# Decoder layer: the next group's mean and deviation of x spread over partitions through DRAM

### Which function is being tuned?

```python
D_MODEL = 1024
BATCH = 8
SEQ = 2048
LN_EPS = 1e-5
D_FF = 4 * D_MODEL
...
def layer_norm(x, g, b):
    xf = x.astype(jnp.float32)
    mu = jnp.mean(xf, axis=-1, keepdims=True)
    var = jnp.mean(jnp.square(xf - mu), axis=-1, keepdims=True)
    return ((xf - mu) * lax.rsqrt(var + LN_EPS) * g + b).astype(x.dtype)
...
def reference(x, positions, ln_in_g, ln_in_b, w_in, ...):
    cos, sin = rope_tables(positions)
    h = layer_norm(x, ln_in_g, ln_in_b)
    for l in range(DEPTH):                      # DEPTH = 1
        mix = token_mixer(h, cos, sin, ...)     # gated linear attention + latent attention, merged by gates
        h = layer_norm(DEEPNORM_ALPHA * h + mix, ln1_g[l], ln1_b[l])
        ff = jnp.square(jax.nn.relu(h @ w_ff1[l])) @ w_ff2[l]
        h = layer_norm(DEEPNORM_ALPHA * h + ff, ln2_g[l], ln2_b[l])
    return h
```

### Which lines change?

The mean and the reciprocal deviation of the next group's tokens no longer pass through TensorE. SP stores each of them (512 values of 4 bytes, one per token, from 128 partitions by 4 columns of `LST`) to a table in DRAM, waits for both stores, and reads each back with a DMA that repeats the row on all 128 partitions, into `XIN[:, 2]` and `XIN[:, 3]`. `x_normalise` reads these in SBUF instead of two PSUM banks. ACT's two small operations for the reciprocal deviation move from the first tile of the second half to the last tile of the first. The diagonals, the two fp32 products and their two PSUM tiles are gone. In SP's program the stores stand behind the fetch of x and, in group 0, behind the wait for the rotary tables.

```diff
--- before.py
+++ after.py
@@ -268,9 +268,6 @@
             for q in range(4):
                 for jl in range(4):
                     T.ring(('f1', g, hf, q, jl), 'F', F)
-                if (hf, q) == (1, 0) and g + 1 < NG:
-                    T.tile(('xmean', g + 1), 6)
-                    T.tile(('xrstd', g + 1), 7)
             for c in range(8):
                 if hf == 0 or g + 1 < NG:
                     T.ring(('f2', g, hf, c, 0), 'FC'[1 - hf], (F, C)[1 - hf])
@@ -293,6 +290,7 @@
     cst_d = nc.dram_tensor("cst", [P, 256], F32, kind="ExternalInput").ap()
     out_d = nc.dram_tensor("out", [D, SEQ], F32, kind="ExternalOutput").ap()
     h_d = nc.dram_tensor("h_spill", [D, SEQ], F32).ap()
+    moments_d = nc.dram_tensor("x_moments", [2, TG], F32).ap()
     rope_d = nc.dram_tensor("rope_tables", [3, P, TG], F32).ap()
 
     with ExitStack() as st:
@@ -316,7 +314,6 @@
         MU = MU2[:, 0, :]
         SEL = sb("SEL", [P, 4, 128], BF16)
         ONES = sb("ONES", [P, 128], BF16)
-        ONESF = sb("ONESF", [P, 128], F32)
         PV = sb("PV", [P, NPV], F32)
         WA2 = sb("WA2", [P, 128], F32)
         A4 = sb("A4", [P, TG], F32)
@@ -346,7 +343,8 @@
         act_step, dve_step = sem("act_step"), sem("dve_step")
         setup = sem("constants_made")
         x_var, x_rstd, x_norm = sem("x_var"), sem("x_rstd"), sem("x_norm")
-        xt_in, x_diag, h_made = sem("x_features_in"), sem("x_diagonals_ready"), sem("h_fp32_ready")
+        xt_in, h_made = sem("x_features_in"), sem("h_fp32_ready")
+        moments_kept, moments_in = sem("x_moments_kept"), sem("x_moments_in")
         h_ready = sem("h_bf16_ready")
         cos_made = sem("cos_made")
         angle, sin_raw, absang = sem("angle"), sem("sin_raw"), sem("abs_angle")
@@ -417,7 +415,7 @@
 
         def x_normal(g, c):
 
-            return (x_norm, 4 + 7 * (g - 1) + c + 1) if c < 7 else T.done('xrstd', g)
+            return x_norm, 4 + 8 * (g - 1) + c + 1
 
         def r_slot(c):
             return XIN[:, c % 4, :] if c % 4 < 2 else TMP[:, c % 4, :]
@@ -496,13 +494,6 @@
                         ins = e.transpose(T[key][:, tt * P:(tt + 1) * P], XA[:, tt, c * P:(c + 1) * P], IDENT)
                         if tt == 3:
                             ins.then_inc(T.fills(*key), 1)
-
-            def x_moments(g):
-
-                pe.wait_ge(x_diag, g)
-                for i, key in enumerate((('xmean', g), ('xrstd', g))):
-                    claim(*key)
-                    e.matmul(T[key], ONESF[:, :], XIN[:, 2 + i, :], start=True, stop=True).then_inc(T.fills(*key), 1)
 
             def gate_tile(kind, g, c):
                 wG, sG, nG = weights(f"{'BGM' if kind == 'mg' else 'BGG'}{c // 4}", g)
@@ -786,8 +777,6 @@
                         for jl in range(4):
                             if hf or q * 4 + jl >= 6:
                                 proj(('f1', g, hf, q, jl), wv, jl * 128, rb)
-                        if (hf, q) == (1, 0) and g + 1 < NG:
-                            x_moments(g + 1)
                     for a, cols in enumerate(parts(g, 2) if hf and g == NG - 1 else []):
 
                         for c in range(8):
@@ -1081,7 +1070,7 @@
                         act.wait_ge(*T.full('f1', g, hf, j // 4, j % 4))
                         act.wait_ge(ff_h, i - 3 if i % 32 >= 4 else 0)
                         e.activation(TMP[:, j % 4, :], T[('f1', g, hf, j // 4, j % 4)], AF.Relu).then_inc(T.empties('f1', g, hf, j // 4, j % 4), 1)
-                        if hf == 1 and j == 0 and g + 1 < NG:
+                        if hf == 0 and j == 15 and g + 1 < NG:
                             x_rstds(g + 1)
                         if hf == 0 and j == 6 and g == 0:
                             rope_sines(1, TMP[:, 4, :], TMP[:, 6, :])
@@ -1107,33 +1096,18 @@
                 dve.wait_ge(x_in[tt], 16 * (g + 1))
                 if g:
                     dve.wait_ge(x_norm, 4)
-                    dve.wait_ge(x_diag, g - 1)
+                    dve.wait_ge(moments_kept, 32 * (g - 1))
                     dve.wait_ge(x_rstd, g + 3)
                 dve.step(e.bn_stats(LST[:, tt, 0:6], xt[:, 0:512]))
                 n = dve.step(e.bn_stats(LST[:, tt, 6:12], xt[:, 512:1024]))
                 dve.wait_step(n)
                 e.bn_aggr(LST[:, tt, 12:14], LST[:, tt, 0:12]).then_inc(x_var, 1)
 
-            def x_diagonals(g):
-
-                dve.wait_ge(x_rstd, g + 3 + 1)
-                dve.wait_ge(x_var, 4 * g + 4)
-                for i in range(2):
-                    for tt in range(4):
-                        ins = e.tensor_scalar(XIN[:, 2 + i, tt * P:(tt + 1) * P], IDENT, LST[:, tt, 12 + 2 * i:13 + 2 * i], None, ALU.mult)
-                ins.then_inc(x_diag, 1)
-
             def x_normalise(g, c):
                 dve.wait_ge(xt_in, 64 * g)
-                dve.wait_ge(*T.full('xmean', g))
-                ins = e.tensor_tensor(XF[:, c, :], XF[:, c, :], T[('xmean', g)], ALU.subtract)
-                if c == 7:
-                    ins.then_inc(T.empties('xmean', g), 1)
-                    dve.wait_ge(*T.done('xmean', g))
-                else:
-                    dve.wait_step(dve.step(ins))
-                dve.wait_ge(*T.full('xrstd', g))
-                e.tensor_tensor(XF[:, c, :], XF[:, c, :], T[('xrstd', g)], ALU.mult).then_inc(x_norm if c < 7 else T.empties('xrstd', g), 1)
+                dve.wait_ge(moments_in, 32 * g)
+                dve.wait_step(dve.step(e.tensor_tensor(XF[:, c, :], XF[:, c, :], XIN[:, 2, :], ALU.subtract)))
+                e.tensor_tensor(XF[:, c, :], XF[:, c, :], XIN[:, 3, :], ALU.mult).then_inc(x_norm, 1)
 
             def x_normalise_first(tt):
                 dve.wait_ge(x_rstd, tt + 1)
@@ -1332,7 +1306,6 @@
                 e.tensor_scalar(TMP[:, 5, :], TMP[:, 4, :], -1.0, None, ALU.mult).then_inc(rope_made, 1)
 
             e.memset(ONES[:, :], 1.0)
-            e.memset(ONESF[:, :], 1.0)
             e.memset(Sst[:, :, :], 0.0)
             e.memset(Sbf[:, :, :], 0.0)
             e.memset(ELAST[:, :], 1.0)
@@ -1478,8 +1451,6 @@
                             x_stats(g + 1, (j - 9) // 2)
                         if hf == 0 and j in (3, 11) and g == 0:
                             rope_angles_of_all() if j == 3 else rope_sign_of_all()
-                        if hf == 1 and j == 1 and g + 1 < NG:
-                            x_diagonals(g + 1)
                         if hf == 1 and j >= 5 and g + 1 < NG:
                             for c in {5: (0,), 7: (1,), 9: (2,), 11: (3,), 12: (4,), 13: (5,), 14: (6,), 15: (7,)}.get(j, ()):
                                 x_normalise(g + 1, c)
@@ -1551,6 +1522,15 @@
                     e.dma_start(out=TMP[32 * q:32 * q + 32, 2, :], in_=rope_d[0, 32 * g:32 * g + 32, :]).then_inc(rope_in, 16)
                     e.dma_start(out=TMP[32 * q:32 * q + 32, 3, :], in_=rope_d[1 + (q + 1) % 2, 32 * g:32 * g + 32, :]).then_inc(rope_in, 16)
 
+            def spread_moments(g):
+
+                sp.wait_ge(x_rstd, g + 4)
+                for m in range(2):
+                    e.dma_start(out=moments_d[m].rearrange("(t p) -> p t", p=P), in_=LST[:, :, 12 + 2 * m], allow_slow_non_contiguous=True).then_inc(moments_kept, 16)
+                sp.wait_ge(moments_kept, 32 * g)
+                for m in range(2):
+                    e.dma_start(out=XIN[:, 2 + m, :], in_=moments_d[m:m + 1, :].partition_broadcast(P)).then_inc(moments_in, 16)
+
             fetch_x(0)
             e.dma_start(out=WA2[:, :], in_=wa2_d[:, :]).then_inc(wa_in, 16)
             for g in range(NG):
@@ -1565,6 +1545,7 @@
                     fetch_x(g + 1)
                     if g == 0:
                         keep_rope()
+                    spread_moments(g + 1)
                     sp.wait_ge(ff_h, 32 * g + 32)
                     for c in range(8):
                         sp.wait_ge(h_made, 8 * g + c + 1)
```

### Where does the old version spend its time?

One profiled execution on the slowest core, in us unless ns is written; L12 is line 12 of the kernel. 1 busy time (PEld: TensorE's weight loads), 2 busy tenths in 40 slices (PEclk: granted clock), 3 DMA queues, 4 the chain that ended last, 5 costly groups with the idle time before them and its releaser, 6 DMA issues.

```text
span 1422.1 us, 23159 instructions; the slowest of 8 cores (1412.7 to 1422.1 us)
## 1 busy us (share of the span) xinstructions
PE 1343.0 (94%) x7376; PEld 649.5 (46%) x7376; DVE 746.0 (52%) x1362; ACT 787.7 (55%) x1333; POOL 82.7 (6%) x157
## 2 busy tenths in 40 slices
PE   4879999999999999999999999999999999999996
PEld 2324547444434446544433444644443334546455
DVE  6643556644664456626454345663654234656235
ACT  2447676324477675514457767551436767667135
POOL 1000000000000000000000000000000000000000
PEclk8979999999999999999999999999999999999998
DMA  8735868999773967999781386799967117775981
GB/s 149 118 59 88 151 118 165 199 183 185 146 159 78 160 119 136 199 177 179 145 169 64 55 153 119 135 205 191 179 134 153 42 34 132 133 132 115 168 150 60
DMA packets 44532, 193.37 MB, mean 136 GB/s; under 512 B 4992, under 2 KB 9344, under 8 KB 27136
## 3 DMA queue, kind: packets, MB, share of 16 engines
q0 software_dynamic: 23824, 153.10, 63.6%
q1 hardware_dynamic: 20160, 38.35, 8.5%
q10 hardware_dynamic: 432, 0.43, 0.1%
HBM read 329.49 MB, written 15.47 MB: 243 GB/s over the span
## 4 chain that ended last, share of the span: by engine, by line
PE 78%; DVE 7%; ACT 6%; issue 6%; DMA 2%; another core or an unknown queue 1%; DVEq 0%; ACTq 0%; POOL 0%; SPq 0%; POOLq 0%
PE psb L452 52%; PE psb L667 4%; PE psb L708 4%; PE psb L617 3%; PE psb L475 3%; PE psb L621 2%; ACT AR L1043 2%; DVE AR L1476 1%; PE psb L645 1%; DMA ws<-wstream 1%; PE psb L630 1%; PE psb L589 1%; PE psb L537 1%; PE psb L533 1%; DMA AR<-x 1%
## 5 line engine op out<-in xcount | busy, mean ns | idle before, releaser
L452 PE MATMUL psb<-Rb,ws 128*128 128x512 bf16 x2096 | 474.6, 380 | 5.6 <-DMA ws<-wstream 2.7
L452 PE MATMUL psb<-AR,ws 128*128 128x512 bf16 (+1 forms) x2432 | 467.7, 345 | 10.6 <-DVE AR L1469 4.2
L452 PEld LDWEIGHTS psb<-AR,ws 128*128 128x128 bf16 x2432 | 235.8, 98 | 224.2 <-issue 22.9
L452 PEld LDWEIGHTS psb<-Rb,ws 128*128 128x128 bf16 x2096 | 203.2, 98 | 251.8 <-issue 21.5
L1083 ACT ACTIVATE TMP<-psb 128x512 f32<-128x512 f32 x128 | 73.9, 604 | 201.4 <-PE psb L452 191.8
L1043 ACT ACTIVATE AR<-psb 128x1024 bf16<-128x1024 f32 (+1 forms) x144 | 139.5, 975 | 67.5 <-PE psb L621 65.8
L1516 POOL DMA_DIRECT2D ws<-wstream x151 | 80.5, 533 | 1282.1 <-PE psb L452 1157.5
L1476 DVE TENSOR_TENSOR AR<-TMP 128x512 bf16<-128x512 f32 x128 | 85.0, 687 | 66.8 <-ACT TMP L1083 66.7
L967 ACT ACTIVATE AR<-R 128x256 bf16<-128x256 f32 (+1 forms) x104 | 48.1, 463 | 115.6 <-DVE R L1301 67.1
L667 PE MATMUL psb<-AR,V 128*128 128x512 bf16 (+3 forms) x320 | 86.8, 359 | 20.0 <-DVE AR L1420 10.7
L617 PE MATMUL psb<-AR,KT 128*128 128x512 bf16 (+3 forms) x320 | 84.2, 354 | 4.5 <-DVE TMP L1409 4.4
(11 more groups left out here) (162 smaller groups left out, 1490.6 us busy)
## 6 DMA issues: line engine op xcount, KB each, us to landing
ws<-wstream POOLq DMA_DIRECT2D x135, 1024.0 KB, 13.1
ws<-wstream POOLq DMA_DIRECT2D x8, 768.0 KB, 10.2
AR<-x_features SPq DMA_DIRECT2D x12, 512.0 KB, 51.9
h_spill<-AR SPq DMA_DIRECT2D x24, 256.0 KB, 24.0
out<-TMP SPq DMA_DIRECT2D x24, 256.0 KB, 2.5
R<-h_spill SPq DMA_DIRECT2D x24, 256.0 KB, 3.6
ws<-wstream POOLq DMA_DIRECT2D x10, 512.0 KB, 10.0
xin<-x SPq DMA_DIRECT2D x6, 512.0 KB, 14.1
```

The source lines that it names most:

```text
L452: ins = e.matmul(T[key][0:m, 0:cols.stop - cols.start], wv[:, kc, col0:col0 + m], rhs[kc][:, cols], start=(kc == 0), stop=(kc == n - 1))
```

### How fast was the old version?

| | before |
|---|---|
| time, median of 2 runs | 1552.57 us (1541.97 to 1563.16) |
| profiled execution, its own time | 1424.02 us |
| its span, slowest core (all cores) | 1422.1 us (1412.7 to 1422.1) |
| PE busy | 1343.0 us (94%) |
| ACT busy | 787.7 us (55%) |
| DVE busy | 746.0 us (52%) |
| POOL's weight queue, share of 16 DMA engines | 63.6% |
| SP's queue, share of 16 DMA engines | 8.5% |

### What was expected?

TensorE was taken to bound the kernel, with DVE lacking slack in the feed-forward's second half. About 30 us three times, less the few us saved, gave 87 us more: 1640 us, 8 times in 10 between 1588 and 1690.

### What happened to the run time?

Change in run time: +11.3%.

| | before | after |
|---|---|---|
| time, median | 1430.18 us (10 runs) | 1598.42 us (11 runs) |
| ratio, 95% interval | | 1.1126 (1.1056 to 1.1197) |
| profiled execution, its own time | 1424.02 us | 1620.38 us |
| core shown here: span | 1422.1 us (core 7) | 1570.7 us (core 3) |
| PE busy on it | 1343.0 us (94%) | 1349.3 us (86%) |

The change makes the kernel 11% slower; the ratio is some 161 us of 1430. The two runs that gave 1552.57 us before were 8 to 10% above the fastest (1424.23 us), and the slowest cores of the profiled execution after ran at a lower granted clock (0.905, against 0.944 on core 3), so before is the median of ten runs here, the ratio compares undisturbed executions alone, and the rows of after are those of core 3.

The account below looks back on a forecast made before the run.

Parts of the forecast that it names:

- removing the products would gain nearly nothing: Feed-forward's second half: removing fp32 products saves 7 us over three groups, but DVE is paced by x, so most becomes waiting.
- the 7 us of a plain sum: Feed-forward's second half: 1.96 us of fp32 products removed, 2.3 us with the gap around them, three times.
- in group 0 the stores would start only when the rotary tables are kept: Group 0: SP sits 66.0 us for the rotary tables, free at 330.63, 21 us after DVE wants the moments.
- in the other groups the stores would stand behind x by features: Other groups: stores queue in SP behind x by features, which itself lands when DVE wants it; weights hold DMA engines 90.9%.
- the 64 small packets per engine: SP's queue: two stores of 512 single values are 64 packets per engine, up to 57 us.
- the shortening: SP's queue: the up to 57 us shrinks once TensorE stalls, the four slots are full and the weights stop.
- The rate: SP's queue: a packet comes through about every 0.9 us per engine, from 1568 packets over 16 engines in 90 us.
- normalising starts 25 to 38 us late, about 30 us three times: DVE, each group: normalising starts 25 to 38 us late; TensorE pays nearly all, about 30 us three times.

### Why the kernel became slower, and where the forecast was too small

The main cause: the moments (the mean and the reciprocal deviation of the next group's tokens) reach DVE some 40 to 55 us too late in each of three groups: 49.5, 56.6 and 57.6 us of idle time before the first normalising operation, 163.8 us in all, where before it waited 10.1 us for x. DVE has no slack there, so TensorE stands idle for almost all of it: its waits for a free PSUM bank, for DVE's squares and for weights grew together from 6.0 to 148.7 us, and the span of a core by 148.6 us. With the stores, the broadcasts and their waits taken out, and everything else of the change left in, the kernel took 1432.92 us, 1.0009 of before (0.9984 to 1.0034); so nothing else of the change costs or gains anything that can be measured.

The moments are late for two reasons. The larger is that each group stores 1024 packets of 4 bytes to DRAM while the weights keep the DMA engines busy. The packets of two queues pass one for one (161 of the weights beside 162 of the stores in 10 us), and a pair takes longer than a packet of the weights alone: 0.65 us alone, 0.99 us for a pair in the changed kernel, and 1.25 us for a pair where the same stores came from ACT's queue and nobody waited for them. So a packet of 4 bytes costs the engines 0.3 to 0.6 us. The profile shows this time in the weights' packets, which grow longer, and not in the small ones, whose own times are about 2% of the engines; what in the engine makes them longer, no run shows. With broadcasts of the same size in the same place but no stores, the kernel took 1.0444 of before in place of 1.1126; the difference, 0.068 or about 97 us, goes with the stores and the wait for them. The smaller reason is the place of the broadcasts in SP's queue, behind the rotary tables in group 0 and behind x by features in the others, together with their own transfer beside the weights: that is the 0.0444, about 63 us, and no run separates the two.

The steps of the forecast, one by one:

- That removing the products would gain nearly nothing, as DVE is paced by x: borne out. With the products gone and no way over DRAM in their place, the ratio was 1.0009 (0.9984 to 1.0034), not the 7 us of a plain sum.
- That in group 0 the stores would start only when the rotary tables are kept, at 330.63 us: borne out; they started at 330.81 us.
- That in the other groups the stores would stand behind x by features, in turn with the weights: borne out by the windows, but the place is only part. Moved to ACT's queue, the same stores left DVE waiting 155.4 us and made the kernel 1.1311 of before.
- That the 64 small packets per engine come through every 0.9 us, 57 us in all, but are shortened because the weights stop once TensorE stalls: the shortening failed, and with it the size. The rate, though taken from packets of 2 KB, was close: a pair took 0.99 us. But in group 1 TensorE ran on for 22 us after DVE stood idle, until 699 us, and the weights, which came at 1.16 MB in 10 us beside the small packets and not at the 1.38 MB in 9 us they had beside x, ran dry only some 25 us after that. The stores were done at 729 us, 52 us after DVE wanted the moments, and the broadcasts, which had no term in the forecast, took 5 us more.
- So the term "normalising starts 25 to 38 us late, about 30 us three times" was mis-sized. By its start times, normalising fell behind by 41 us in group 0 (21 us of the rotary tables, 14 of the stores and 6 of the broadcasts) and by 53 us in each of groups 1 and 2. The forecast difference was 87 us, and the measured ratio is 161 us of 1430. That the forecast time of 1640 us and its range of 1588 to 1690 held 1598.42 us was luck: the time before on record, 1552.57 us, was itself too high. Added to 1430 us, the same forecast is 1517 us in a range of 1466 to 1568, below the measured time.

My first theory of the result, that the wait is all and the traffic costs at most 10 us, fell too. With the same stores issued from ACT's queue and nobody waiting for them, the kernel was 1.0589 of before, and TensorE waited 76.8 us for weights. In the changed kernel these weight waits are only 9.2 us, since TensorE stands idle for the moments while the weights catch up: there the two prices seem to be paid together, as a longer wait for the moments.

The Trainium skill, DMA: Bandwidth & Descriptors, section Queues, rings and completion order, says that a DMA engine goes round between the queues that have work, packet by packet. The trace agrees, with 161 beside 162 packets in 10 us. The same page of the Trainium skill, section Specifications, puts the smallest transfer for line rate at 512 bytes and says that below it the engine does a read-modify-write. The runs point the same way for the two sizes that were set side by side: with as many packets of 512 bytes the ratio was 1.0103, with 4 bytes 1.0589. No run here shows the read-modify-write itself.

What stays open: whether it is the 4 bytes as such that are dear, or that 16 engines write neighbouring values of one small table; with packets of 512 bytes each had a block of its own, so that run changed both. Nor does any run show why a pair took 1.25 us with the stores from ACT's queue and 0.99 us from SP's. Packets of 16 bytes to a table as small left DVE waiting 115.2 us in place of 163.8, but that run also slowed DVE's own operations from 0.69 to 1.07 us. A version whose moments arrive in time was not made.

### What carries over to other kernels?

A store of single values is as many packets as values, 512 here for 2 KB. Next to the saturated weight stream each cost 0.3 to 0.6 us of an engine, where one of the stream's own packets of 7 KB takes 0.65 us. So price such a way by its packets and by what they do to the other queue, not by its bytes. And do not count on the stream to stop when the engine behind it stalls: it first fills the slots that are free, here for another 25 us. Before moving work off TensorE, look at which wait ends last in that stage: here the products cost 7 us of TensorE's time that DVE's wait for x hid, and the way in their place stood in a queue that was already the last to deliver.

### What did the runs show of the hardware?

- A 4-byte store packet cost a DMA engine 0.3 to 0.6 us beside the weights (0.65 us for a packet of the weights' queue alone, 0.99 and 1.25 us for a pair in two kernels), as longer packets of the weights: the small packets' own times were 2.1 and 1.6% of the engines. But 661 packets of SP's queue beside 45 of the weights went through in 5 us once the weights ran low (335 to 340 us in group 0 of the changed kernel), at most 0.12 us each. So the price shows only beside a busy stream.
- Store packets of 512 bytes, 219 in 10 us, left the weights 232 packets in that time, against 248 alone and 128 beside stores of 4 bytes.
- TensorE's granted clock fell in its idle stretch and took some time to come back. These are windows in group 0 of the changed kernel (after the length: busy us and instructions of PE, PEld, DVE, ACT, POOL, then granted clock, DMA share, GB/s):

```profile
290.00:317.00 27.00, 26.58 (x124) 11.85 (x121) 4.16 (x6) 5.98 (x10) 1.60 (x4) 1.00 1.01 185
317.00:353.00 36.00, 0.00 (x0) 0.00 (x0) 2.50 (x4) 0.42 (x1) 0.53 (x1) 0.54 0.69 89
353.00:367.00 14.00, 7.11 (x17) 2.24 (x18) 13.27 (x23) 8.42 (x13) 0.00 (x0) 0.62 0.00 0
367.00:400.00 33.00, 33.00 (x146) 14.52 (x144) 9.76 (x17) 11.23 (x19) 2.11 (x4) 0.94 0.90 168
```

  It was near the lower of its two levels (0.54) over 36 us without products, and 0.62 in the next 14 us, in which DVE's squares set the pace anyway. Where TensorE sets the pace again, from 367 us on, it was 0.94: an estimated 2 us lost in that group (0.06 of 33 us). Over the whole run PE was busy 1349.3 us, against 1340.7 us in the kernel with the way over DRAM left out.
